# A first expert of 64 slots and another order of the expert turns in an encoder trunk with eight experts

### What is the reference?

```python
def swiglu(h, w_gate, w_up, w_down):
    return (jax.nn.silu(h @ w_gate) * (h @ w_up)) @ w_down

def moe_swiglu(h, router_w, router_b, w_gate, w_up, w_down):
    Bn, S, D = h.shape                       # 1, 256, 1024
    ht = h.reshape(Bn * S, D)
    logits = (ht @ router_w).astype(jnp.float32) + router_b.astype(jnp.float32)
    top_val, top_idx = lax.top_k(logits, TOP_K)          # 2 of 8
    gates = jax.nn.softmax(top_val, axis=-1)
    combine = jnp.sum(jax.nn.one_hot(top_idx, N_EXPERTS, dtype=jnp.float32) * gates[..., None], axis=1)
    out = jnp.zeros_like(ht)
    for e in range(N_EXPERTS):               # D_EXPERT = 3584
        out = out + combine[:, e:e + 1] * swiglu(ht, w_gate[e], w_up[e], w_down[e])
    return out.reshape(Bn, S, D)
```

### Which lines change?

The first turn becomes a half turn, with its own code: its 64 slots are gathered by columns, straight into the layout that the half turn reads, in two halves that are copied apart, instead of by rows with a transpose behind. The order of kinds changes; the seven sorted experts keep their slot counts (one of 128, three of 96, three of 64). Counters of half turns shift by one, since the first turn no longer goes through them, and a half turn waits for its step of `half_hid` before it turns the slots.

```diff
--- before.py
+++ after.py
@@ -34,7 +34,7 @@
 UNIT = 2048
 RING = 14
 HALF = UNIT // 2
-KINDS = ("three", "half", "three", "three", "half", "full", "three", "half")
+KINDS = ("half", "three", "three", "three", "half", "full", "half", "half")
 SLOTS = {"full": 128, "three": 96, "half": 64}
 SPLITS = 4
 AHEAD = 3
@@ -432,6 +432,8 @@
         half_taken = sem("half_taken")
         half_copied = sem("half_copied")
         half_turned = sem("half_turned")
+        first_gathered = sem("first_gathered")
+        first_x = sem("first_x")
         half_x = sem("half_x")
         half_act = sem("half_act")
         half_hid = sem("half_hid")
@@ -928,7 +930,7 @@
                                  ACT.Copy).then_inc(ehi_ready, 1)
 
             def gathered_copy(p):
-                s.wait_ge(half_taken, p.half + 1)
+                s.wait_ge(half_taken, p.half)
                 s.activation(xg, bank[7][:, :], ACT.Copy).then_inc(half_copied, 1)
 
             def gathered_columns(p):
@@ -940,7 +942,10 @@
             def take(p):
                 {"full": gathered_hi, "three": gathered_columns, "half": gathered_copy}[p.kind](p)
 
-            take(places[0])
+            for h in range(2):
+                s.wait_ge(first_gathered, h + 1)
+                s.activation(xs[:, :, 64 * h:64 * h + 64], bank[(7, 3)[h]][:, 0:256].rearrange("p (j n) -> p j n", n=64),
+                             ACT.Copy).then_inc(first_x, 1)
 
             def full_expert(p, after_it, final):
                 mine = [HEAD]
@@ -1366,7 +1371,7 @@
 
             def turn_rows(p):
 
-                pe.wait_ge(half_copied, p.half + 1)
+                pe.wait_ge(half_copied, p.half)
                 for j in range(4):
                     mm = pe.transpose(bank[1][:, j * P:(j + 1) * P], xg[:, j * P:(j + 1) * P], ident[:, :])
                 mm.then_inc(half_turned, 1)
@@ -1386,7 +1391,14 @@
             def take(p):
                 {"full": gather, "three": gather_columns, "half": gather_rows}[p.kind](p)
 
-            take(places[0])
+            pe.wait_ge(disp_ready, 2)
+            for h in range(2):
+                for c in range(4):
+                    for t in range(TT):
+                        d = 4 * h + c
+                        mm = pe.matmul(bank[(7, 3)[h]][:, c * 64:c * 64 + 64], normed[:, t, d * P:(d + 1) * P],
+                                       disp[:, t, 0:64], start=(t == 0), stop=(t == TT - 1))
+                mm.then_inc(first_gathered, 1)
 
             def full_wide(p, at, sc, b, middle=None, taken=False):
 
@@ -1406,12 +1418,14 @@
                                              (wh[:, r, cols], wl[:, r, cols]), kk == 0, kk == DT - 1)
                         mm.then_inc(half_done, 1)
 
-            def half_wide(p, at, sc, b):
+            def half_wide(p, at, sc, b, first=False):
 
                 n_, w = wide_units(sc), columns[sc][1] // 2
                 k = DT // n_
                 for g in range(n_):
                     u = at[sc] + g
+                    if first and k * g % 4 == 0:
+                        pe.wait_ge(first_x, k * g // 4 + 1)
                     pe.wait_ge(loaded[(MOE + u) % RING], p.loads(u))
                     for r in range(k):
                         kk = k * g + r
@@ -1462,10 +1476,10 @@
                     three_order[0] = (0, 1)
                     three_wide(p, gate_at, 0, 0, taken=True)
                 else:
-                    pe.wait_ge(half_x, p.half + 1)
+                    pe.wait_ge(half_x, p.half)
                     half_wide(p, gate_at, 0, 0)
 
-            first_wide(places[0])
+            half_wide(places[0], gate_at, 0, 0, first=True)
 
             def turn_slots(p):
 
@@ -1557,7 +1571,9 @@
                 for sc in range(1, NS):
                     half_wide(p, gate_at, sc, sc % 2)
                     if sc == 1:
-                        pe.wait_ge(added, p.turn * 4)
+                        pe.wait_ge(half_hid, p.step(1))
+                        if p.turn:
+                            pe.wait_ge(added, p.turn * 4)
                         turn_slots(p)
                     turn_hidden(sc - 1)
                     if sc == NS - 1 and after_it is None:
@@ -2029,7 +2045,7 @@
                                     xhi[:, 4 * h:4 * h + 4, 0:P].bitcast(F32), ALU.subtract).then_inc(elo_ready, 1)
 
             def gathered_x(p):
-                d.wait_ge(half_turned, p.half + 1)
+                d.wait_ge(half_turned, p.half)
                 d.tensor_copy(xs.rearrange("p j n -> p (j n)"), bank[1][:, :]).then_inc(half_x, 1)
 
             for t in range(TT):
```

### Where does the old version spend its time?

One profiled execution on the slowest core, in us unless ns is written; L12 is line 12 of the kernel. 1 busy time (PEld: TensorE's weight loads), 2 busy tenths in 40 slices (PEclk: granted clock), 3 DMA queues, 4 the chain that ended last, 5 costly groups with the idle time before them and its releaser, 6 DMA issues.

```text
span 1302.4 us, 22071 instructions
## 1 busy us (share of the span) xinstructions
PE 1278.1 (98%) x9683; PEld 799.5 (61%) x9683; DVE 434.0 (33%) x643; ACT 356.2 (27%) x540; POOL 40.3 (3%) x72
## 2 busy tenths in 40 slices
PE   8999999999999999999999999999999999999997
PEld 8879999989888544534444544453358886445333
DVE  5976544565576200010000001001049993100100
ACT  6455444446334100100000010000047882000000
POOL 6500000010000000000000000000000000000000
PEclk9999999999999999999999999999999999999999
DMA  8398556653324499999999999999999999999996
GB/s 277 126 318 279 181 192 194 188 168 130 130 98 145 173 367 391 379 413 408 410 412 408 409 411 401 374 385 412 407 411 408 407 403 409 409 369 381 412 407 258
DMA packets 139153, 418.75 MB, mean 322 GB/s; under 512 B 9201, under 2 KB 48809, under 8 KB 128297
## 3 DMA queue, kind: packets, MB, share of 16 engines
q1 hardware_dynamic: 138824, 416.72, 83.6%
q10 hardware_dynamic: 224, 0.54, 0.1%
HBM read 416.19 MB, written 1.05 MB: 320 GB/s over the span
## 4 chain that ended last, share of the span: by engine, by line
PE 85%; DMA 5%; DVE 5%; ACT 2%; SPq 2%; issue 1%; DVEq 0%; ACTq 0%
PE bank L1451 22%; PE bank L1619 11%; PE bank L1065 10%; PE bank L1066 10%; PE bank L1067 10%; PE bank L1419 10%; PE bank L1551 3%; DMA ring<-in_moe_w_gate 2%; DMA ring<-in_moe_w_up 1%; DMA ring<-in_moe_w_down 1%; DVE arena L525 1%; PE bank L1382 1%; DVE wlo L553 1%; ACT whi L547 1%; PE bank L1597 1%
## 5 line engine op out<-in xcount | busy, mean ns | idle before, releaser
L1451 PE MATMUL bank<-ring,arena 128*32 128x256 f32 (+3 forms) x3072 | 300.7, 416 | 0.9 <-DMA ring<-in_moe_w_gate 0.6
L553 DVE TENSOR_TENSOR wlo<-ring,whi 128x1024 fp32r<-128x1024 f32 x202 | 247.8, 1245 | 103.1 <-ACT whi L547 101.2
L547 ACT ACTIVATE whi<-ring 128x1024 fp32r<-128x1024 f32 x202 | 211.6, 1059 | 97.2 <-PE bank L1067 86.3
L1451 PEld LDWEIGHTS bank<-ring,arena 128*32 128x32 f32 (+1 forms) x3072 | 132.8, 119 | 157.2 <-issue 113.6
L1065 PE MATMUL bank<-xhi,whi 128*128 128x256 f32 x608 | 174.0, 286 | 4.5 <-DVE xlo L1714 2.1
L1066 PE MATMUL bank<-xlo,whi 128*128 128x256 f32 x608 | 171.9, 283 | 0.0
L1067 PE MATMUL bank<-xhi,wlo 128*128 128x256 f32 x608 | 171.9, 283 | 0.0
L1619 PE MATMUL bank<-ring,arena 128*32 128x256 f32 (+1 forms) x1344 | 149.9, 451 | 0.0
L1419 PE MATMUL bank<-ring,arena 128*64 128x512 f32 (+1 forms) x768 | 148.5, 540 | 0.0
L1065 PEld LDWEIGHTS bank<-xhi,whi 128*128 128x128 f32 x608 | 116.4, 191 | 6.5 <-DVE wlo L553 2.6
L1066 PEld LDWEIGHTS bank<-xlo,whi 128*128 128x128 f32 x608 | 116.5, 192 | 0.4
(11 more groups left out here) (282 smaller groups left out, 965.2 us busy)
## 6 DMA issues: line engine op xcount, KB each, us to landing
ring<-in_moe_w_gate SPq DMA_DIRECT2D x112, 1024.0 KB, 12.0
ring<-in_moe_w_up SPq DMA_DIRECT2D x112, 1024.0 KB, 13.7
ring<-in_moe_w_down SPq DMA_DIRECT2D x112, 1024.0 KB, 13.9
ring<-in_od_w_in SPq DMA_DIRECT2D x12, 1024.0 KB, 5.2
ring<-in_ffn_w_gate SPq DMA_DIRECT2D x11, 1024.0 KB, 7.8
ring<-in_ffn_w_up SPq DMA_DIRECT2D x11, 1024.0 KB, 6.4
ring<-in_ffn_w_down SPq DMA_DIRECT2D x11, 1024.0 KB, 5.0
ring<-in_ev_w_in SPq DMA_DIRECT2D x6, 1024.0 KB, 9.2
```

What stands on the lines that cost most here:

```text
L547: eng.activation(split_half(whi, u, h), raw_half(u, h), ACT.Copy).then_inc(hi_ready, 1)
L553: eng.tensor_tensor(split_half(wlo, u, h), raw_half(u, h), split_half(whi, u, h).bitcast(F32), ALU.subtract).then_inc(lo_ready, 1)
L1451: mm = pe.matmul(bank[b + part][m * q:m * q + m, 0:c], lhs, view(MOE + u, k)[:, r, c * q:c * q + c], start=(kk == 0), stop=(kk == DT - 1))
```

### How long did it take before?

| what | before |
|---|---|
| time, median of 3 runs | 1303.28 us (1301.94 to 1306.44) |
| the profiled execution: its time, its span | 1304.2 us, 1302.4 us |
| PE, weight load, DVE, ACT busy | 1278.1, 799.5, 434.0, 356.2 us |
| HBM read | 416.19 MB, 320 GB/s over the span |
| share of the queue of loads (q1) | 83.6% of 16 engines' span |
| granted clock of TensorE | 0.997 |
| in_moe_w_gate, up, down | 112 loads each, 1024.0 KB |

### Faster or slower?

New time over old: 0.9977, so close to no change.

The changed kernel takes 1300.45 us (median of 20 runs, 1297.45 to 1304.15) against 1303.57 us before (20 runs); the ratio is 0.9977 with a 95% interval of 0.9969 to 0.9985. That is 3.1 us faster, inside the range of the prediction, but well under half of the 8.3 us that it named. The profiled execution took 1299.11 us, with a span of 1297.1 us; 1.5 us of its distance to the 1302.4 us of before arose ahead of the first expert, which the change does not touch.

What follows compares the result with a forecast made beforehand. It took the weight loads to set the pace from about 440 us, stopped only by a full ring. Terms of -7, -8.6, +13.8 and -5.7 made -7.5 us; with perhaps another microsecond either way, it predicted 1295 us, range 1288 to 1301.

Steps and rivals of the forecast that it cites:

- the 8.3 us that it named: Whole kernel: the gain down to the predicted 1295 us; faster was given a chance of 0.85.
- the loads set the pace: From about 440 us: unblocked weight loads move about 411 GB/s, 107 us per expert; every slice below that is lost.
- The run of three: Three 96-slot turns in a row: the third starts with the ring full and loses its whole excess, +13.8 us.
- The dip behind the 128-slot turn: 96-slot turn at 1140 to 1205 us: its 3.3 + 2.4 us loss vanishes with a half turn there, -5.7 us.
- what the first turn gives: First turn as half turn: loads restart earlier, -7 us, and its slices no longer lose time, -8.6 us.
- The 7 us: Load queue waiting from 405.58 through 441.98 us: a half turn gives its first unit back after 1.7 us, -7.
- The 8.6 us: First turn's slices: losses of 3.5, 1.6, 2.5 and about 1 us before 455.8 go, as half turns drain faster.
- the 7.5: Whole kernel: the four terms together, -7.5 us.
- the last turn's end on its last load: Last expert, still a half turn: with the ring less full, perhaps another microsecond either way.
- The way to slower named beforehand: Ring full through second and third 96-slot turns, no earlier restart: 1,311 us; slower overall had chance 0.06.
- The overflow passes: First expert: if it has more than 64 rows, these passes run and add far over 1,000 us.

### Why was the prediction right in direction and too large by a factor of more than two?

**The main cause of what was measured.** Two effects work against each other. Giving the first expert 64 slots is worth 10.8 us: with that alone, and the other seven turns in the old order, the kernel took 1292.87 us against 1303.67. The new order gives 7.6 us of it back (1300.45 against 1292.87), because three 96-slot turns now stand in a row. Such a turn behind another one takes TensorE 123.1 us, and its weights need 107.5 us; the ring of 14 units is full by the second, so the third loses its whole excess in loads that stand still. The page after shows this: the two slices of the second lose 3.4 us, and the four of the third (330, 341, 369 and 381 GB/s, where an unblocked slice has about 411) lose 17.6 us. With a half turn between the second and the fourth turn, the same kinds in another order, these low slices disappear and the kernel takes 1287.96 us, although some of 363 to 398 GB/s come back where a 96-slot turn stands behind the 128-slot one.

**That the loads set the pace, and that a microsecond in which the ring stops them is lost: right.** With no 96-slot turn at all the kernel took 1278.89 us, 21.6 us under the change; the gaps in the change's slices below 411 GB/s had summed to 21.0. With the first eight units of the ring given back together instead of one by one, the loads restarted 10.8 us later (12.0 by the first load that waited), and the kernel took 10.5 us longer. Inside the run of three it is TensorE that sets the pace: from the second of these turns on it waits for no load, and the stops of the loads are the other side of that.

**The run of three, forecast to cost 13.8 us: right in kind, and about 1 us too small.** Against the kernel with the first turn alone changed, the first four turns are 14.8 us longer in the trace. The prediction took the pace of a 96-slot turn from one that followed a half turn (120.9 us). Behind another 96-slot turn it is 123.1, since the turn before leaves more to finish: 5.52 us of its products stand behind the gather, against 3.65 behind a half turn. The kernel before with four 96-slot turns in a row took 1338.23 us, against 1339.5 reckoned with the excess of 15.8 us and 1333.5 with 13.8.

**The dip behind the 128-slot turn, forecast to give 5.7 us: right in kind.** A half turn stands there now, the slices of 369 and 381 GB/s are gone, and the last four turns are 6.1 us shorter than before, and 7.6 shorter than in the kernel with the first turn alone changed. Run of three and dip together were forecast at +8.1 us; the two kernels that differ only in whether that 96-slot turn stands second or seventh differ by 7.6.

**The step that failed: what the first turn gives was sized at 15.6 us (7 for the earlier restart, 8.6 for the turn's stops), and it is 10.8.** Three things were in it.

First, the restart. The 7 us set the load that waits for the *second* unit, in the kernel before, against the return of the *first* unit after. Like with like, the second unit's load is out 434.98 - 430.99 = 4.0 us after the first gate product against 441.98 - 432.67 = 9.3 before, so 5.3 us; the first unit's load starts 1.9 us after that product against 8.1, so 6.2 us.

Second, the stops of the first turn. The 8.6 us had about 1 us just behind the restart in them, where nothing was lost: the kernel before moved 421 GB/s from 443 to 455 us. The three slices behind that lose 7.3 us by the unblocked mean of 409.6 GB/s. With the 64 slots alone the first four turns are 12.5 us shorter, close to 5.3 + 7.3 = 12.6. The split itself is known only so far that the restart is 5.3 to 6.2 us of it, and the stops are the rest.

Third, what came behind. With the 64 slots alone the last four turns are 1.5 us longer (432.0 against 430.5), 1.1 of it in the last turn, and the median gain, 10.8 us, is smaller again than the traces' 11.3.

The first two come to 15.6 - 12.5 = 3.1 us and the third to 1.7; together 4.8. With the order at 7.6 instead of 8.1 that leaves 7.5 - 4.8 + 0.5 = 3.2 us of the 7.5, and 3.1 were measured. As the 10.8 and the 7.6 are measured, this sum has to close: it says where the difference lies and is no further proof. (The 8.3 us named had almost another microsecond in it, for the last turn's end on its last load.)

**The way to slower named beforehand** (ring full through two turns of the run, and no earlier restart) did not occur: the loads did restart earlier, and only from the third turn on did they stand. But it is what happens with the first turn left at 96 slots and the new order behind it (1338.23 us): then all three turns behind the first lose their excess. The overflow passes, which would have added more than 1,000 us, did not run.

**What no run settled:** why the last turn of the kernel with the 64 slots alone is 1.1 us longer than before. Its trace shows 0.3 us of wait for a load of `in_moe_w_down` there that the kernel before does not have, and 0.5 us more from the issue of the output's store to the end of the span (7.5 against 7.0); 1.1 us is also near the spread of single runs.

### What carries over to other kernels?

Where a ring of buffers is fed by a stream that is the bottleneck, put the turns that consume slower than the stream between turns that consume faster, and never in a row: the ring absorbs one excess and most of a second (here 13 to 16 us a turn, with a ring of 14 units, by estimate 36 us of loads), and everything beyond that is lost. The Trainium skill, "Perfetto Trace Analysis", section "Optimization Strategy", says that regimes with different busiest engines may gain by being interleaved; the runs here agree, with 12.5 us between three in a row and none in a row, for the same kinds of turn, and 4.9 us between two and none. When the stream stands still ahead of a phase, count its restart from the return of the same buffer in both kernels, as a microsecond there was about one at the end (10.8 to 12.0 us later, 10.5 us longer).

### What did the runs show of the hardware?

Over the same four units a pass with 64 slots took 7.02 us and one with 32 slots 3.59 us: by the program the second has four products of 32 columns side by side where the first has two of 64. Both passes stand in the chain of the kernel after:

```profile
582.20 7.02 PE bank L1465 x32
...
589.66 3.59 PE bank L1465 x64
```

The Trainium skill, "TensorEngine Tiling (Array Packing)", section "Theoretical Speedup", gives up to 2 times for a dimension of 64 and up to 4 times for 32; the ratio here, 1.96, agrees with nearly the full step from one to the other.

The half turn is the elastic one. It took 78.1 us with a full ring at its start, 84.8 behind a 96-slot turn, 93.7 behind the 128-slot turn, 95.5 between two 96-slot turns, and 107.9 behind another half turn, where it is paid at the pace of its loads (107.5 us). The 96-slot turn keeps to 120.7 to 123.1 us wherever it stands, but for the first place (114.2), where there is no turn before it to be finished. A busy TensorE told nothing of this: the page has it 98% busy before and 96% after, and in the kernel with no 96-slot turn still 90%, 24.8 us faster than before.
